# The first FFN's scale loaded ahead of its shift, with the shift of chunk 0 added as bias columns

## The chip, the core and the metric

The kernel runs on one core of one Trainium2 chip. The metric is the device time of one execution in microseconds (us). A change of less than 0.3% (about 3.4 us here) can hardly be told from none. The engines are PE (TensorE, matmuls), DVE (VectorE), ACT (ScalarE), POOL (GpSimd) and SP (SyncE, which only issues DMAs here). In rows, PEld is PE's loading of weights, and SPq, ACTq, POOLq are DMA issues on an engine's queue.

## The reference, cut to what matters

One transformer block on 256 tokens of width 1024 in fp32 (two FFNs around a token mixer), and behind it two further layers with a mixture of experts. Nine vectors of width 1024 (shift, scale and gate for each of three sublayers) come from the condition c. The change touches the beginning only:

```python
cond = silu(c)                                     # 1024
mod = cond @ w_ada + b_ada                         # 1024 x 9216; sh1, sc1, gt1, sh2, ... are its ninths
u = rmsnorm(h, g_norm_ffn1) * (1 + sc1) + sh1      # 256 x 1024
a, b = split(u @ w_ffn1_in)                        # 1024 x 2*2816
h = h + 0.5 * gt1 * ((silu(a) * b) @ w_ffn1_out)   # 2816 x 1024
```

## The kernel before

**Weights.** Every product is made of three fp16 products: weights and tokens are each split into a high and a low fp16 part (whi, wlo; uhi, ulo), and high x high, high x low and low x high are summed (`split_mm`, L752). Weights arrive as fp32 tiles ("units") of 128x2048 in a ring of six slots (`raw`). SP loads them in order (`load`, L562), each once the low part of the unit six before is made; ACT makes the high part (`hi_part`, L445) and DVE the low part (`lo_part`, L470), both three units ahead of PE.

**The first FFN** runs over 11 chunks of 256 hidden columns, three units each: a (the SiLU side), b and o (the rows of the output matrix). PE's `stage1` makes a and b of a chunk: 2 sides x 2 column tiles x 8 input tiles x 3 = 96 matmuls of 256 columns. Then ACT applies SiLU (`chunk`, L1823), DVE multiplies (L2341), both split the hidden rows into fp16 parts (L1825, L2346), and PE adds the chunk before to the output (`down`, 24 matmuls of 512 columns), in output banks that `open_y` (L824) has zeroed with four matmuls. The order within a chunk is: stage1 of chunk c, then down of chunk c-1. Each engine has its own order written out by hand, and semaphores join them. Between its own low parts DVE sums the later modulation blocks, which POOL loads (`ada_block`, L550) in quarters, each when the quarter of the block before has been summed (`ada_sum`).

**The start.** The first modulation vectors are needed before the first FFN. ACT's queue loads the shift's weights (four pieces of 1 MB; four slots of the ring are lent to them), x, and then the scale's weights (L543, `ada_first`). For each, DVE sums six of eight row groups, multiplied by cond (`ada_first_sums`, L2361); PE multiplies the other two directly (`ada_direct`, L1052, fp32 matmuls of one column) and adds up the sums across partitions with a column of ones (`ada_ones`, L1058). x is normalized (ACT L1766, DVE L2285), transposed on PE (L884), multiplied by the scale column and added to the shift column on ACT (`norm_out`, L1816), and split into uhi and ulo by DVE (`norm_split`, L2333 and L2334). DVE's order at this point is: scale sums, low part of unit 0, shift and scale columns (L2502 to L2509), token split, low parts 1 and 2, chunks. Warming matmuls without use (`stay_warm`, L904; five more in L855) stand between PE's small pieces of work.

Of the kernel before, what the change touches and what calls it, by code (L numbers as in the profile page):

```python
# [74 lines left out]
ADA_STARTED = 13  # L75
# [99 lines left out]
def build(nc, a, out):  # L175
    small_d, b1_d, b2_d = a["const_small"], a["const_block1"], a["const_block2"]
    with ExitStack() as ctx:
# [20 lines left out]
        zero8 = sb("zero8", [P, 8])  # L198
        cond = sb("cond", [P, 8])
# [24 lines left out]
        def region(base):  # L224
# [19 lines left out]
        acc_sh3 = area[:, 14336:15360]  # L244
        acc_gt3 = area[:, 0:D]
# [109 lines left out]
        sc3_sum = sem("sc3_sum")  # L355
        ada_in = [[sem(f"ada_in{b}{i}") for i in range(4)] for b in range(2)]
        ada_late = [sem(f"ada_late{i}") for i in range(4)]
        vec_t, cond_made, vec_out, ang_made, sin_made = (
            sem(n) for n in ("vec_t", "cond_made", "vec_out", "ang_made", "sin_made"))
# [5 lines left out]
        b1_in, wpool_in, pool_d, pool_mm, pool_hi, pool_lo = (  # L365
            sem(n) for n in ("b1_in", "wpool_in", "pool_d", "pool_mm", "pool_hi", "pool_lo"))
# [158 lines left out]
        def steps(eng, ph, body):  # L525

            n_pairs = 4
            with eng.Fori(0, n_pairs) as i:
                for j in (1, 2):
                    body(2 * i + j, Unit(ph.u0 + 3 * j - 1, i), j % 2)  # L530
            for c in range(2 * n_pairs + 1, ph.n):
                body(c, Unit(ph.u0 + 3 * c - 1), c % 2)
# [7 lines left out]
        def ada_first(eng, b):  # L540

            for j in (0, 3, 1, 2):
                eng.dma_start(first_w[b][j], w_ada[:, 2 * j:2 * j + 2, b * D:(b + 1) * D]).then_inc(ada_in[b][j], 16)  # L543
# [12 lines left out]
        def _(sp):  # L556
# [28 lines left out]
            def phase(ph):  # L585
                load(Unit(ph.u0), ph.src("a", 0))
                load(Unit(ph.u0 + 1), ph.src("b", 0))
                if ph is ffn1:
                    sp.wait_ge(ada_sum, 6)
                    sp.wait_ge(ada_pe, 1)  # L590

                def step(c, u, par):
                    load(u, ph.src("a", c))
                    load(u + 1, ph.src("b", c))
                    load(u + 2, ph.src("o", c - 1))
                steps(sp, ph, step)
                load(Unit(ph.u0 + 3 * ph.n - 1), ph.src("o", ph.n - 1))
# [40 lines left out]
        def _(pool):  # L638
# [12 lines left out]
            def rope_tables():  # L651
                pool.wait_ge(stack_in, 16 * 20)
                pool.wait_ge(rows_in, 48)
                link(pool.tensor_copy(tr[0], posi))
                link(pool.tensor_scalar(tr[0], tr[0], small[:, C_INVF:C_INVF + 1], None, ALU.mult))
                link(pool.tensor_scalar(tr[1], tr[0], float(1 / TWO_PI), ROUND, ALU.mult, ALU.add))
                link(pool.tensor_scalar(tr[1], tr[1], -ROUND, None, ALU.add))
                for part in (PI_1, PI_2, PI_3):
                    link(pool.tensor_scalar(tr[2], tr[1], -part, None, ALU.mult))
                    link(pool.tensor_tensor(tr[0], tr[0], tr[2], ALU.add))  # L660
                link(pool.tensor_scalar(tr[1], tr[0], float(np.pi / 2), None, ALU.add))
                link(pool.tensor_scalar(tr[2], tr[1], float(np.pi), -TWO_PI, ALU.is_gt, ALU.mult))
# [3 lines left out]
                pool.tensor_scalar(tr[1], tr[1], pi, -pi, ALU.min, ALU.max).then_inc(ang_made, 1)  # L666
# [34 lines left out]
            pool.memset(flag[:, 4:5], 0.0).then_inc(pool_d, 1)  # L701
# [45 lines left out]
        def _(pe):  # L747
# [14 lines left out]
            def stage1(u, ph_banks, norm=None):  # L762
                for side in range(2):
                    pe.wait_ge(lo_made, (u + side).count(1))
                    s_ = (u + side).slot
                    for ft in range(2):
                        for k in range(KT):
                            if side == 0 and ft == 0:
                                norm_tiles(norm, k)
                            w = slice(k * 256 + ft * P, k * 256 + ft * P + P)  # L770
                            last = split_mm(ps[:, ph_banks + side, ft * T:(ft + 1) * T], whi[:, s_, w], wlo[:, s_, w],
                                            uhi[:, k, :], ulo[:, k, :], k == 0, k == KT - 1)
                    last.then_inc(used, 1)
# [77 lines left out]
            def phase(ph, slots, between, q=None):  # L851
                if q is None:
                    open_y()
                    for _ in range(5):
                        pe.matmul(ps[:, 3, :], ident16, zeros16[:, :], start=False, stop=False, skip_group_check=True)  # L855
                    stage1(Unit(ph.u0), 4, 0)
                else:
                    stage1_by_tokens(Unit(ph.u0), q)
                    open_y()

                def step(c, u, par):
# [4 lines left out]
                    stage1(u, 4 + 2 * par)  # L866
# [7 lines left out]
                steps(pe, ph, step)  # L874
# [4 lines left out]
            def transposes(n):  # L879

                for t in range(TT):
                    pe.wait_ge(xn_made, 2 * n + t + 1)
                    for k in range(KT):
                        last = pe.transpose(ps[:, 4 + k // 2, (k % 2) * T + t * P:(k % 2) * T + (t + 1) * P],  # L884
# [160 lines left out]
            pe.matmul(ps[:, 2, 0:16], zeros16[0:1, 0:P], zeros16[0:1, 0:16], start=True, stop=False, skip_group_check=True)  # L1045

            def ada_direct(b, warm=0):
                pe.wait_ge(ada_in[b][3], 16)
                for c in range(8):
                    stay_warm(warm, 1)  # L1050
                    for k in range(2):
                        last = pe.matmul(ps[:, 2, 8 * b + c:8 * b + c + 1], first_w[b][3][:, k, c * P:(c + 1) * P],  # L1052
# [3 lines left out]
            def ada_ones(b, cs):  # L1056
                for c in cs:
                    last = pe.matmul(ps[:, 2, 8 * b + c:8 * b + c + 1], acc1[:, b * D + c * P:b * D + (c + 1) * P],  # L1058
                                     ones[:, 0:1], start=False, stop=True, skip_group_check=True)
                return last  # L1060

# [3 lines left out]
            pe.transpose(ps[:, 0, 0:V_N], vstack[0:V_N, :], small[0:V_N, C_IDENT:C_IDENT + V_N])  # L1065
            pe.transpose(ps[:, 0, P:P + B_N], bstack[0:B_N, :], small[0:B_N, C_IDENT:C_IDENT + B_N]).then_inc(vec_t, 1)
# [76 lines left out]
            pe.wait_ge(pool_d, 1)  # L1143
# [606 lines left out]
        def _(act):  # L1750
# [57 lines left out]
            def norm_out(n, acols, bcols):  # L1808

                for kp in range(4):  # L1810
                    act.wait_ge(xt_made, 4 * n + kp + 1)
                    if kp >= 2:
                        act.wait_ge(u_lo, 4 * n + kp - 1)
                    for i in range(2):
                        k = 2 * kp + i
                        last = act.activation(hreg[:, 512 * (kp % 2) + i * T:512 * (kp % 2) + (i + 1) * T],  # L1816
                                              ps[:, 4 + kp, i * T:(i + 1) * T], ACT.Identity,
# [8 lines left out]

            def gt_row(m, half, bank):
                act.wait_ge(mod_mm, (2, 3, 5, 6, 7, 8)[2 * m + half])
# [3 lines left out]
            def phase(ph):  # L1832
                ahead(Unit(ph.u0), 2)
                chunk(Unit(ph.u0 + 1), ph.g0, 0)

                def step(c, u, par):
                    ahead(u, 4 if ph is ffn2 and isinstance(c, int) and c == ph.n - 1 else 3)
                    chunk(u + 1, ph.g0 + c, par)
                    if isinstance(c, int) and c == 9 and ph is ffn1:
                        gt_row(0, 0, 4)  # L1840
                        gt_row(0, 1, 5)
                        act.wait_ge(ang_made, 1)
# [46 lines left out]
            ada_first(act, 1)  # L1889
# [368 lines left out]
        def _(dve):  # L2258
# [69 lines left out]
            def norm_split(n):  # L2328

                for kp in range(4):  # L2330
                    dve.wait_ge(u_f, 4 * n + kp + 1)
                    uf = hreg[:, 512 * (kp % 2):512 * (kp % 2) + 512].rearrange("p (k n) -> p k n", k=2)
                    link(dve.tensor_copy(uhi[:, 2 * kp:2 * kp + 2, :], uf))  # L2333
                    dve.tensor_tensor(ulo[:, 2 * kp:2 * kp + 2, :], uf, uhi[:, 2 * kp:2 * kp + 2, :], ALU.subtract)\  # L2334
# [8 lines left out]

            def chunk_lo(g, par):
# [3 lines left out]
            def ada_first_sums(b, cuts, ks=range(6)):  # L2348

                for k in ks:  # L2350
                    if k % 2 == 0:
                        dve.wait_ge(ada_in[b][k // 2], 16)
                    edges = cuts if k == 5 else (0, D)
                    if k:
                        dve.wait_ge(ada_sum, 6 * b + k)
# [34 lines left out]
            def phase(ph):  # L2390
                ahead(Unit(ph.u0), 2)
                chunk(ph, 0, ph.g0, 0)
# [85 lines left out]
            ada_first_sums(0, (0, D))  # L2478
            dve.wait_ge(vec_t, 2)
            dve.tensor_copy(vecb[:, :], ps[:, 0, P:P + B_N]).then_inc(dve_step, 1)  # L2480
            n_step[0] += 1
            dve.tensor_copy(vec[:, :], ps[:, 0, 0:V_N]).then_inc(vec_out, 1)
            dve.wait_ge(vec_out, 1)
# [35 lines left out]
            dve.wait_ge(mod_mm, 4)  # L2519
# [479 lines left out]
```

## Time and profile before

| | us |
|---|---|
| median of 3 runs | 1144.24 (1143.15 to 1146.55) |
| span of the profiled execution | 1139.9 |
| PE busy (share of the span) | 1100.7 (97%) |
| DVE busy | 878.2 (77%) |
| ACT busy | 628.9 (55%) |
| POOL busy | 90.0 (8%) |
| mean DMA rate over the span | 239 GB/s |

The span goes from the first to the last instruction of one profiled execution; its own full time isn't listed, and the median of the timed runs lies 4.3 us above the span. PEclk is the granted clock of TensorE as a share of 2.4 GHz. A busy share is a mean over stages with different limits, so what a stage is worth is read from its own rows.

### The profile page before, as it was taken

What the parts mean: (1) busy time and instruction counts of PE and PEld (TensorE: products, weight loads), DVE (VectorE), ACT (ScalarE), POOL (GpSimd) and SP (SyncE); (2) the same over time, 40 slices, a digit from 0 to 9 for tenths busy, and PEclk for the clock granted to TensorE, in tenths of its full rate; (3) what the DMA queues carried; (4) which work ended last, traced back from release to release, by engine and by line L of the source; (5) the groups of instructions that cost most, each with busy time, mean ns of one, the idle gap of its engine ahead of it and who ended that gap; (6) DMA issues with size and microseconds to landing.
All of it is one profiled execution on the core that took longest, in us unless ns stands there. A gap on an engine that the chain in (4) does not pass through costs nothing.

```text
span 1139.9 us, 25157 instructions
## 1 busy us (share of the span) xinstructions
PE 1100.7 (97%) x10832; PEld 843.2 (74%) x10832; DVE 878.2 (77%) x1108; ACT 628.9 (55%) x780; POOL 90.0 (8%) x104
## 2 busy tenths in 40 slices
PE   6999999999999999999999999999989999999996
PEld 5777776688788487777678784877758878587773
DVE  4799799789775885556667757899966785799995
ACT  1654344453456564344466445878755644687872
POOL 1115521061000110000000000000000000000000
PEclk9999999999999999999999999999999999999998
DMA  9999899566644677655555225499994322569991
GB/s 340 372 368 373 277 347 353 174 213 195 212 148 149 209 258 271 221 198 156 159 167 192 77 75 227 160 385 417 414 296 146 139 74 95 239 223 393 416 377 39
DMA packets 134718, 271.95 MB, mean 239 GB/s; under 512 B 9428, under 2 KB 98104, under 8 KB 126296
## 3 DMA queue, kind: packets, MB, share of 16 engines
q1 hardware_dynamic: 124248, 231.79, 57.1%
q0 software_dynamic: 7904, 29.25, 7.3%
q10 hardware_dynamic: 2464, 9.44, 2.2%
q8 instruction: 78, 1.28, 0.5%
q14 instruction: 24, 0.20, 0.1%
HBM read 269.41 MB, written 1.05 MB: 237 GB/s over the span
## 4 chain that ended last, share of the span: by engine, by line
PE 81%; DVE 9%; ACT 4%; DMA 3%; issue 3%; ACTq 0%; DVEq 0%; SPq 0%
PE ps L752 66%; PE ps L1652 3%; DVE wlo L470 2%; DMA area<-in_w_ada_dram 2%; PE ps L1700 1%; PE ps L894 1%; PE ps L1248 1%; PE ps L1278 1%; DVE area L2859 1%; PE ps L912 1%; PE ps L1288 1%; PE ps L1277 1%; ACT area L1803 1%; PE ps L1085 1%; DVE bnst L2298 0%
## 5 line engine op out<-in xcount | busy, mean ns | idle before, releaser
L470 DVE SCALAR_TENSOR_TENSOR wlo<-raw,whi 128x2048 f16<-128x2048 f32 (+4 forms) x212 | 467.0, 2233 | 36.9 <-ACT whi L445 35.8
L445 ACT ACTIVATE whi<-raw 128x2048 f16<-128x2048 f32 (+4 forms) x212 | 385.5, 1849 | 30.3 <-DMA raw<-in_exp_w_gate_up_dram 10.5
L752 PE MATMUL ps<-uhi,whi 128*128 128x256 f16 (+2 forms) x1328 | 329.3, 260 | 2.7 <-DVE ulo L2324 2.4
L752 PE MATMUL ps<-ulo,whi 128*128 128x256 f16 (+2 forms) x1328 | 329.1, 260 | 0.0
L752 PE MATMUL ps<-uhi,wlo 128*128 128x256 f16 (+2 forms) x1328 | 329.0, 260 | 0.0
L752 PE MATMUL ps<-whi,hreg 128*128 128x512 f16 (+1 forms) x656 | 204.0, 380 | 0.0
L752 PEld LDWEIGHTS ps<-area,whi 128*128 128x128 f16 (+2 forms) x2168 | 145.5, 99 | 13.3 <-issue 7.1
L752 PE MATMUL ps<-area,whi 128*128 128x96 f16 (+2 forms) x2168 | 155.0, 210 | 0.0
L752 PE MATMUL ps<-area,wlo 128*128 128x96 f16 (+2 forms) x1084 | 149.4, 210 | 0.0
L752 PEld LDWEIGHTS ps<-uhi,whi 128*128 128x128 f16 (+1 forms) x1328 | 130.1, 98 | 25.3 <-issue 10.7
L752 PEld LDWEIGHTS ps<-ulo,whi 128*128 128x128 f16 (+1 forms) x1328 | 130.0, 98 | 15.2 <-issue 1.9
L752 PEld LDWEIGHTS ps<-uhi,wlo 128*128 128x128 f16 (+1 forms) x1328 | 130.0, 98 | 11.5
L752 PE MATMUL ps<-wlo,hreg 128*128 128x512 f16 (+1 forms) x328 | 124.8, 380 | 0.0
L752 PEld LDWEIGHTS ps<-whi,hreg 128*128 128x128 f16 (+1 forms) x656 | 68.9, 105 | 70.2 <-issue 2.3
L752 PEld LDWEIGHTS ps<-area,wlo 128*128 128x128 f16 (+2 forms) x1084 | 107.3, 99 | 0.0
L2375 DVE SCALAR_TENSOR_TENSOR area<-area,cond 128x512 f32 (+1 forms) x94 | 72.0, 766 | 10.8 <-DMA area<-in_w_ada_dram 7.5
L1823 ACT ACTIVATE hreg<-ps 128x512 f32<-128x512 f32 x22 | 13.1, 598 | 113.1 <-PE ps L752 112.9
L752 PEld LDWEIGHTS ps<-wlo,hreg 128*128 128x128 f16 (+1 forms) x328 | 34.5, 105 | 33.8 <-issue 2.0
L2341 DVE SCALAR_TENSOR_TENSOR hreg<-ps,hreg 128x512 f32<-128x512 f32 x22 | 15.1, 687 | 44.8 <-ACT hreg L1823 44.8
L550 POOL DMA_DIRECT2D area<-in_w_ada_dram x48 | 34.9, 727 | 160.1 <-DVE area L2375 128.4
L1825 ACT ACTIVATE hreg<-hreg 128x512 f16<-128x512 f32 x22 | 13.8, 629 | 57.9 <-DVE hreg L2341 57.9
L2019 ACT ACTIVATE xn<-ps,x 128x128 f32<-128x128 f32 (+1 forms) x48 | 19.8, 417 | 41.9 <-DVE x L2647 24.7
(364 smaller groups left out, 1417.6 us busy)
## 6 DMA issues: line engine op xcount, KB each, us to landing
raw<-in_exp_w_gate_up_dram SPq DMA_DIRECT2D x64, 1024.0 KB, 8.6
raw<-in_w_ffn_in_dram SPq DMA_DIRECT2D x44, 1024.0 KB, 7.0
raw<-in_w_in_dram SPq DMA_DIRECT2D x34, 1024.0 KB, 7.2
area<-in_w_ada_dram POOLq DMA_DIRECT2D x48, 512.0 KB, 7.3
raw<-in_w_ffn_out_dram SPq DMA_DIRECT2D x22, 1024.0 KB, 7.6
raw<-in_exp_w_down_dram SPq DMA_DIRECT2D x22, 1024.0 KB, 9.6
raw<-in_w_out_dram SPq DMA_DIRECT2D x12, 1024.0 KB, 5.1
x<-in_exp_w_down_dram SPq DMA_DIRECT2D x6, 1024.0 KB, 10.0
```

The source lines that it names most:

```text
L445: act.activation(whi[:, u.slot, 0:n], raw[:, u.slot, 0:n], ACT.Copy, scale=SW)\
L470: dve.scalar_tensor_tensor(out=wlo[:, u.slot, 0:n], in0=raw[:, u.slot, 0:n], scalar=SW, in1=whi[:, u.slot, 0:n], op0=ALU.mult, op1=ALU.sub ...
L550: eng.dma_start(aring[:, j, :, :], w_ada[:, 2 * j:2 * j + 2, c0:c0 + ADA_BLOCK]).then_inc(ada_late[j], 16)
L752: last = pe.matmul(o, st, mv, start=start and i == 0, stop=stop and i == 2, skip_group_check=True)
L894: ins = pe.transpose(ps[:, 4 + 2 * t + k // 4, (k % 4) * P:(k % 4 + 1) * P], xn[:, t, k * P:(k + 1) * P], ident)
L912: pe.matmul(o, st[:, k, xs], res_one, start=k % 4 == 0 and i == 0, stop=False, skip_group_check=True)
L1652: last = pe.matmul(ps[0:SLOTS, 6 + n, :], e_whole[i % 4][:, f * SLOTS:(f + 1) * SLOTS], whole[i % 2][:, f * D + n * HALF:f * D + (n + 1) * ...
L1823: act.activation(s_act, ps[:, 4 + 2 * par, :], ACT.Silu, scale=1.0 / S).then_inc(silu_made, 1)
L1825: act.activation(hhi[:, par, :], h_f32, ACT.Copy).then_inc(h_hi, 1)
L2019: last = act.activation(sb2[h % 2][:, SPLIT[t]], ps[:, 2 + h % 2, SPLIT[t]], ACT.Exp, scale=scale_of(h), bias=st[:, 1, t:t + 1], accum_out ...
L2341: dve.scalar_tensor_tensor(out=h_f32, in0=ps[:, 5 + 2 * par, :], scalar=SX / S, in1=s_act, op0=ALU.mult, op1=ALU.mult).then_inc(h_made, 1)
L2375: ins = dve.scalar_tensor_tensor(out=v, in0=w, scalar=cond[:, k:k + 1], in1=v, op0=ALU.mult, op1=ALU.add)
```

## The change

The two first modulation blocks change places: scale first, with x behind the first two of its four pieces, then the shift. Chunk 0 runs on tokens without the shift, in a place of their own (`u0hi`, `u0lo`, in the unused gate rows). Behind chunk 0's 96 matmuls PE now does the shift's direct products and column sums, waits for the shift column and its two fp16 parts (`sh16`), and multiplies them with chunk 0's weights: 96 matmuls of one column into bank 7 (`shift_biases`). ACT adds the results as a bias in chunk 0's SiLU, DVE in its other side (`first_chunk`). A second pass of norm_out and norm_split with the shift makes the tokens of all other chunks. The output banks are opened behind chunk 1's stage1, since the transposed tokens now stay in banks 0 to 3; the shift of 13 to 14 in `ada_sum` moves POOL's first late block behind the shift's last sum. PE's loop of chunks loses its first pair, which is written out.

```diff
-ADA_STARTED = 13
+ADA_STARTED = 14
+        u0hi, u0lo = (gt[:, i, :].bitcast(F16).rearrange("p (k n) -> p k n", k=KT) for i in range(2))
...
+        def ada_first(eng, b, js):
+            c0 = (M_SC1, M_SH1)[b]
+            for j in js:
+                eng.dma_start(first_w[b][j], w_ada[:, 2 * j:2 * j + 2, c0:c0 + D]).then_inc(ada_in[b][j], 16)
... SP, phase
                 load(Unit(ph.u0), ph.src("a", 0))
+                if ph is ffn1:
+                    sp.wait_ge(ada_in[0][2], 16)
                 load(Unit(ph.u0 + 1), ph.src("b", 0))
                 if ph is ffn1:
-                    sp.wait_ge(ada_sum, 6)
+                    sp.wait_ge(ada_sum, 7)
                     sp.wait_ge(ada_pe, 1)
+                    sp.wait_ge(ada_in[1][3], 16)
... PE
+            def shift_biases(u):
+                for side in range(2):
+                    s_ = (u + side).slot
+                    for ft in range(2):
+                        for k in range(KT):
+                            w = slice(k * 256 + ft * P, k * 256 + ft * P + P)
+                            c = 2 * side + ft
+                            last = split_mm(ps[:, 7, c:c + 1], whi[:, s_, w], wlo[:, s_, w], sh16[:, 0, k:k + 1],
+                                            sh16[:, 1, k:k + 1], k == 0, k == KT - 1)
                     last.then_inc(used, 1)
...
                 if q is None:
-                    open_y()
-                    for _ in range(5):
-                        pe.matmul(ps[:, 3, :], ident16, zeros16[:, :], start=False, stop=False, skip_group_check=True)
-                    stage1(Unit(ph.u0), 4, 0)
+                    stage1(Unit(ph.u0), 4, 0, (u0hi, u0lo))
+                    shift_sums()
+                    pe.wait_ge(sh1_made, 2)
+                    shift_biases(Unit(ph.u0))
...
-                    stage1(u, 4 + 2 * par)
+                    if q is None and isinstance(c, int) and c == 1:
+                        stage1(u, 6, 1, None, (bias_out, 1))
+                        pe.wait_ge(h_made, 2)
+                        open_y()
+                    else:
+                        stage1(u, 4 + 2 * par)
...
+            def shift_sums():
+                ada_direct(1)
+                pe.wait_ge(ada_sum, 13)
+                ada_ones(1, range(4))
+                pe.wait_ge(ada_sum, 14)
+                ada_ones(1, range(4, 8)).then_inc(mod_mm, 1)
...
+            transposes(0)
+            pe.wait_ge(diag_made, 2)
+            stay_warm(4, 4)
             pe.wait_ge(ada_sum, 6)
-            ada_ones(0, range(8))
-            pe.wait_ge(diag_made, 2)
-            stay_warm(12, 1)
-            transposes(0)
-            ada_direct(1, 2)
-            stay_warm(5, 1)
-            pe.wait_ge(ada_sum, 12)
-            ada_ones(1, range(4))
-            pe.wait_ge(ada_sum, 13)
-            ada_ones(1, range(4, 8)).then_inc(mod_mm, 1)
-            stay_warm(5, 1)
+            ada_ones(0, range(4))
+            pe.wait_ge(ada_sum, 7)
+            ada_ones(0, range(4, 8)).then_inc(mod_mm, 1)
+            stay_warm(6, 4)
... ACT
+            def first_chunk(u_b):
+                act.wait_ge(used, u_b.count(1))
+                act.activation(bias0[:, :], ps[:, 7, 0:4], ACT.Copy, scale=1.0 / S).then_inc(bias_out, 1)
+                act.wait_ge(bias_out, 1)
+                act.wait_ge(u_lo, 8)
+                for ft in range(2):
+                    c = slice(ft * T, (ft + 1) * T)
+                    last = act.activation(s_act[:, c], ps[:, 4, c], ACT.Silu, scale=1.0 / S, bias=bias0[:, ft:ft + 1])
+                last.then_inc(silu_made, 1)
...
-            ada_first(act, 0)
+            ada_first(act, 0, (0, 3))
             for t in range(TT):
                 act.dma_start(x[:, t, :], a["x"][0, t * P:(t + 1) * P, :]).then_inc(x_in, 16)
+            ada_first(act, 0, (1, 2))
...
-            norm_out(0, acol[:, 0, :], adacols[:, 0:8])
+            norm_out(0, acol[:, 0, :], zero8[:, :])
             for i in range(1, AHEAD):
                 hi_part(act, Unit(i))
+            act.wait_ge(sh1_made, 1)
+            norm_out(1, acol[:, 0, :], adacols[:, 0:8])
             phase(ffn1)
... DVE
-            ada_first_sums(0, (0, D))
+            ada_first_sums(0, range(4))
+            rms_xn(0)
+            ada_first_sums(0, range(4, 6))
...
-            ada_first_sums(1, (0, HALF, D), range(2))
-            rms_xn(0)
-            ada_first_sums(1, (0, HALF, D), range(2, 6))
             lo_part(dve, Unit(0))
...
-            shift_columns(0, ps[:, 2, 0:8], B_SH1)
-            scale_columns(0, ps[:, 2, 8:16], B_SC1, V_G1)
-            norm_split(0)
-            for i in range(1, AHEAD):
-                lo_part(dve, Unit(i))
+            scale_columns(0, ps[:, 6, 0:8], B_SC1, V_G1)
+            norm_split(0, u0hi, u0lo)
+            lo_part(dve, Unit(1))
+            ada_first_sums(1)
+            lo_part(dve, Unit(2))
+            dve.wait_ge(mod_mm, 2)
+            shift_columns(0, ps[:, 6, 8:16], B_SH1)
+            dve.wait_ge(dve_step, n_step[0])
+            dve.tensor_copy(sh16[:, 0, :], adacols[:, 0:8]).then_inc(sh1_made, 1)
+            dve.wait_ge(sh1_made, 1)
+            dve.tensor_tensor(sh16[:, 1, :], adacols[:, 0:8], sh16[:, 0, :], ALU.subtract).then_inc(sh1_made, 1)
+            norm_split(1, uhi, ulo)
             phase(ffn1)
```

## Rows read from the trace of the kernel before

**Rows 1.** Stretches: length, busy us (instructions) of each engine, PEclk, DMA share, GB/s

```profile
70.00:200.00 130.00, 129.82 (x991) 96.92 (x989) 115.18 (x108) 56.28 (x46) 46.70 (x49) 1.00 0.98 342
```

**Rows 2.** Waits of PE, 53 to 200 us: us, times, longest

```profile
PE ps L752 <- issue: 0.2, 1, 0.2
```

**Rows 3.** Timeline of ACT, SiLUs of chunks 0 to 2: start, us

```profile
53.30 0.60 ACT L1823 ACTIVATE hreg<-ps 128x512 f32<-128x512 f32 x1
63.78 0.60 ACT L1823 ACTIVATE hreg<-ps 128x512 f32<-128x512 f32 x1 [2.57 <-PE ps L752]
79.44 0.60 ACT L1823 ACTIVATE hreg<-ps 128x512 f32<-128x512 f32 x1 [5.77 <-PE ps L752]
```

**Rows 4.** Stretches behind the first FFN, sum of 200 to 240 us

```profile
sum 40.00, PE 39.17 PEld 29.94 DVE 30.19 ACT 21.17 POOL 4.15; mean PE 4.90 PEld 3.74 DVE 3.77 ACT 2.65 POOL 0.52
```

**Rows 5.** Chain that ended last, 0 to 60 us: start, us, what

```profile
7.91 25.65 DMA area<-in_w_ada_dram
...
40.11 2.25 PE ps L855 x5
```

**Rows 6.** Timeline of all engines, start of the kernel

```profile
19.76 1.06 ACT L1766 ACTIVATE xn<-x 128x1024 f32<-128x1024 f32 x1 [13.18 <-DMA x<-in_x_dram]
...
33.59 2.73 DVE L2361 SCALAR_TENSOR_TENSOR area<-area,cond 128x1024 f32<-128x1024 f32 x3 [0.85 <-DMA area<-in_w_ada_dram]
...
33.80 1.91 ACT L445 ACTIVATE whi<-raw 128x2048 f16<-128x2048 f32 x1 [9.91 <-DMA raw<-in_w_ffn_in_dram]
```

**Rows 7.** Timeline of DVE, 33 to 56 us

```profile
36.24 2.28 DVE L470 SCALAR_TENSOR_TENSOR wlo<-raw,whi 128x2048 f16<-128x2048 f32 x1
...
38.71 0.17 DVE L2509 TENSOR_TENSOR acol<-acol,vecb 128x8 f32<-128x8 f32 x1
...
40.42 0.69 DVE L2334 TENSOR_TENSOR ulo<-hreg,uhi 128x512 f16<-128x512 f32 x1
...
43.79 0.69 DVE L2334 TENSOR_TENSOR ulo<-hreg,uhi 128x512 f16<-128x512 f32 x1
```

**Rows 8.** DMA issues from 10.5 to 11, and to 130 us: KB, us to landing

```profile
raw<-in_w_ffn_in_dram SPq DMA_DIRECT2D x1, 1024.0 KB, 23.2
...
area<-in_w_ada_dram POOLq DMA_DIRECT2D x20, 512.0 KB, 7.8
```

**Rows 9.** DMA queues, 20 to 32 us: packets, MB, share of 16 engines

```profile
q10 hardware_dynamic: 969, 3.73, 78.4%
q1 hardware_dynamic: 1036, 1.04, 24.7%
```

**Rows 10.** Timeline of PE, warming matmuls

```profile
21.38 5.03 PE L904 MATMUL ps<-zeros,diag 128*128 128x512 f16 x12
...
38.93 1.18 PE L824 MATMUL ps<-zeros 1*128 1x512 f16 x4 [0.17 <-DVE acol L2509]
```

**Rows 11.** Stretches around the two falls of the clock

```profile
39.70:43.10 3.40, 3.40 (x12) 1.44 (x11) 2.95 (x6) 2.99 (x7) 0.15 (x1) 0.50 1.07 386
...
206.60:210.30 3.70, 3.70 (x35) 3.70 (x34) 3.47 (x3) 0.79 (x2) 0.00 (x0) 1.00 0.11 38
210.40:213.70 3.30, 3.30 (x7) 0.88 (x6) 2.93 (x3) 2.31 (x4) 0.00 (x0) 0.50 0.91 305
```

**Rows 12.** Timeline of PE, fp32 matmuls of one column

```profile
9.70 6.96 PE L1052 MATMUL ps<-cond,raw 128*128 128x1 f32 x32 [3.30 <-DMA raw<-in_w_ada_dram]
...
206.58 3.63 PE L1085 MATMUL ps<-small,area 128*128 128x1 f32 x32
```

**Rows 13.** Timeline of PE, first and last of 24 router matmuls

```profile
704.75 0.17 PE L752 MATMUL ps<-whi,uhi 128*128 128x16 f16 x1 [0.49 <-DVE ulo L2326]
...
705.32 0.17 PE L752 MATMUL ps<-whi,ulo 128*128 128x16 f16 x1
```

**Rows 14.** Groups of weight loads: count, busy us, mean ns

```profile
L752 PEld LDWEIGHTS ps<-whi,uhi 128*128 128x128 f16 x176 | 16.7, 98 | 7.5 <-issue 4.3 <-DVE ulo L2326 2.0
```

**Rows 15.** Timeline, POOL's first late block

```profile
36.92 2.93 POOL L550 DMA_DIRECT2D area<-in_w_ada_dram  x4 [31.73 <-DVE area L2361]
```

More of the change, by code:

```diff
@@ L524, in build, with steps @@
         ffn2 = Phase(U_FFN2, FFN_CHUNKS, FFN_CHUNKS, ffn_src(a["w_ffn2_in"][0], a["w_ffn2_out"][0]))
-        def steps(eng, ph, body):
+        def steps(eng, ph, body, ahead_of_loop=0):
             n_pairs = 4
-            with eng.Fori(0, n_pairs) as i:
+            for c in range(1, 2 * ahead_of_loop + 1):
+                body(c, Unit(ph.u0 + 3 * c - 1), c % 2)
+            with eng.Fori(0, n_pairs - ahead_of_loop) as i:
                 for j in (1, 2):
-                    body(2 * i + j, Unit(ph.u0 + 3 * j - 1, i), j % 2)
+                    c = 2 * ahead_of_loop + j
+                    body(2 * i + c, Unit(ph.u0 + 3 * c - 1, i), j % 2)
             for c in range(2 * n_pairs + 1, ph.n):
@@ L760, in norm_tiles, with stage1 @@
                     pe.wait_ge(u_lo, 4 * norm + k // 2 + 1)
-            def stage1(u, ph_banks, norm=None):
+            def stage1(u, ph_banks, norm=None, x16=None, side1=None):
+                xh, xl = x16 or (uhi, ulo)
                 for side in range(2):
                     pe.wait_ge(lo_made, (u + side).count(1))
+                    if side and side1 is not None:
+                        pe.wait_ge(*side1)
                     s_ = (u + side).slot
@@ L771, in stage1 @@
                             last = split_mm(ps[:, ph_banks + side, ft * T:(ft + 1) * T], whi[:, s_, w], wlo[:, s_, w],
-                                            uhi[:, k, :], ulo[:, k, :], k == 0, k == KT - 1)
+                                            xh[:, k, :], xl[:, k, :], k == 0, k == KT - 1)
+                    if x16 is None:
+                        last.then_inc(used, 1)
+            def shift_biases(u):
[7 more added lines that the diff above has]
+                                            sh16[:, 1, k:k + 1], k == 0, k == KT - 1)
                     last.then_inc(used, 1)
@@ L873, in step @@
                         down(u + 2, *hT(1 - par))
-                steps(pe, ph, step)
+                steps(pe, ph, step, 1 if q is None else 0)
                 u, v = Unit(ph.u0 + 3 * ph.n - 2), Unit(ph.u0 + 3 * ph.n - 1)
@@ L1833, in phase @@
                 ahead(Unit(ph.u0), 2)
-                chunk(Unit(ph.u0 + 1), ph.g0, 0)
+                if ph is ffn1:
+                    first_chunk(Unit(ph.u0 + 1))
+                else:
+                    chunk(Unit(ph.u0 + 1), ph.g0, 0)
                 def step(c, u, par):
@@ L2342, in chunk, with first_chunk @@
                                          op0=ALU.mult, op1=ALU.mult).then_inc(h_made, 1)
+            def first_chunk():
+                dve.wait_ge(silu_made, 1)
+                for ft in range(2):
+                    c = slice(ft * T, (ft + 1) * T)
+                    ins = dve.tensor_scalar(h_f32[:, c], ps[:, 5, c], 1.0 / S, bias0[:, 2 + ft:3 + ft], ALU.mult, ALU.add)
+                link(ins)
+                dve.scalar_tensor_tensor(out=h_f32, in0=h_f32, scalar=SX, in1=s_act, op0=ALU.mult, op1=ALU.mult).then_inc(h_made, 1)
             def chunk_lo(g, par):
@@ L2346, in chunk_lo, with ada_first_sums @@
                 dve.tensor_tensor(hlo[:, par, :], h_f32, hhi[:, par, :], ALU.subtract).then_inc(h_lo, 1)
-            def ada_first_sums(b, cuts, ks=range(6)):
+            def ada_first_sums(b, ks=range(6)):
                 for k in ks:
@@ L2352, in ada_first_sums @@
                         dve.wait_ge(ada_in[b][k // 2], 16)
-                    edges = cuts if k == 5 else (0, D)
+                    edges = (0, HALF, D) if k == 5 else (0, D)
                     if k:
-                        dve.wait_ge(ada_sum, 6 * b + k)
+                        dve.wait_ge(ada_sum, 7 * b + k)
                     for c0, c1 in zip(edges, edges[1:]):
@@ L2391, in phase @@
                 ahead(Unit(ph.u0), 2)
-                chunk(ph, 0, ph.g0, 0)
+                if ph is ffn1:
+                    first_chunk()
+                else:
+                    chunk(ph, 0, ph.g0, 0)
                 chunk_lo(ph.g0, 0)
```

61 lines of the change are left out of this document (30 added, 31 removed).

## The prediction

> **What bounds the kernel now.** The table of stretches comes first [rows 1]. Of the 130 us from 70 to 200, inside the first FFN, TensorE (PE) is busy 129.8, VectorE (DVE) 115 and ScalarE (ACT) 56. The list of waits says the same from the other side: between 53 and 200 us PE waits 0.2 us in all [rows 2]. The pace is PE's own arithmetic: the SiLUs of ACT, released by PE, come 10.5 us after each other from chunk 0 to 1 (96 matmuls of 256 columns, 0.109 each) and 15.7 us from then on (24 of 512 columns for the down projection added, 0.22 each) [rows 3]. So nothing inside the first FFN can be made up later: whatever moves PE's first real matmul, or puts work between its chunks, moves the end by as much. Nor is there slack behind it to swallow a delay: from 200 to 240 us PE is busy 39.2 of 40 us [rows 4].
>
> What sets the start? The chain of waits follows the last block of the modulation weights to 33.6 us, its sums, the low part of weight tile 0 (wlo, L470), the scale columns (L2509), and then the opening and five warming matmuls of PE up to 42.36 us [rows 5]. The reader should see that two arrivals meet here. The scale's last sums end at 36.3 us, and the first FFN weights (a0) free ACT's high part (L445) at 33.8 us; DVE does wlo from 36.24 to 38.5, and only then the columns, done at 38.88 [rows 6, 7].
>
> **The change part by part.**
>
> *Scale first.* ACT's queue carried shift (4 MB), x (1 MB), scale (4 MB). The first 5 MB were in at 19.8 us, where the first Square was waiting for x [rows 6]. Now scale and x are these 5 MB, so the scale's last sums (2.7 us) end about 24 us, and with PE's column sums the scale is ready near 30 us (estimate from those rows). That would be 8 us sooner than 38.4. But a0 isn't sooner. It is issued by SP at 10.5 us and took 23.2 us to land [rows 8]; from 20 to 32 us SP's queue (q1) moved 1.04 MB, just a0, beside 3.73 MB of ACT's queue (q10), in about as many packets: 1,036 to 969 [rows 9]. The two share packet by packet, and a0 has packets a quarter as big, so it lands when the block beside it ends. In the new order that block is the shift, as large, in the same place. I take 33.8 us again. SP's new waits change nothing: behind the first (scale in, about 20) stands b0, behind the second (scale summed, shift's second piece in, about 27) a1 and all later loads, and none of them would be served before a0 is through at 32. And on DVE the low part of weight tile 0 still stands ahead of the scale columns, so these wait for a0, scale or no scale: high part to 35.71, low part 2.28 (0.5 us sooner, the sums being done) to 38.0, columns 0.4: 38.4 instead of 38.9. Gain 0.5 us, not 8.
>
> *Start of chunk 0.* The first pair of token tiles was split at 41.1 us, the last at 44.5 [rows 7]; now 40.6 and 44.0. PE no longer issues the opening and five warming matmuls first (the last ended at 42.36 [rows 5, 10]), so it begins at 40.6, at the low clock. In the rows twelve warming matmuls from 21.38 ran 5.0 us at the low level (0.42 each for 512 columns, 1.2 GHz), and behind the opening of 38.9 the clock was at half to 43.1, 4.2 us [rows 5, 10, 11]; at about 4.5 us, half of it lost, 96 x 0.109 + 2.25 us from 40.6 ends at 53.3, against 53.27 before; between 52.5 (rise at 43.1 again) and 53.4. I take 53.0: -0.3 (from -0.8 to +0.1). The added norm output has a bias of zero and costs what it did.
>
> *Shift sums on PE, now behind chunk 0.* These were done while PE had nothing else; now PE does them in order between two chunks. 16 direct products and 8 column sums are 48 records of one fp32 column: 32 such took 3.63 us at the high clock (0.113 each) and 6.96 at the low (0.217) [rows 12]. The clock was still high for the 32 at 206.58 and at half from 210.4 on [rows 11, 12], so I charge 32 x 0.113 + 16 x 0.217 = 7.1 us; bounds 5.4 and 10.4. DVE's own shift sums (six row groups, two of which take 2.73 us [rows 6], the first one less: 7.4 us) start behind the low part of tile 1, at about 47, and end at 54.3, before PE asks at 56.6: nothing. If tile 1 (held until scale is in, landing about 37, its high part due at 42.7 on ACT) were over 5 us late, that cover would go, and each us more would cost one.
>
> *Columns and wait.* PE then waits for the shift column, its fp16 part and the rest: three dependent operations of 0.16 to 0.19 us plus hops [rows 7]: 0.65 us.
>
> *Bias columns.* 4 x 8 x 3 = 96 fp16 matmuls of one column, each with its weights. No such row exists; the nearest, 16 columns, come 0.025 us apart (24 from 704.75 to 705.32, the router) [rows 13]: 2.4 us. At half clock I double it: 4.8. The upper bound takes each load's 98 ns as not overlapped [rows 14]: 9.4. I take 4.8, nearest to that row.
>
> *Second norm.* ACT and DVE take 5.6 us from columns to the last split (38.88 to 44.48 [rows 7]); that runs under the 5 us of bias work and chunk 1's first tiles, which need it pair by pair: nothing. With PE faster it would bind (below). Queued behind it are low parts 3 and 4 and chunk 0's hidden rows: low 3 about 9 us behind the columns, where side 1 of chunk 1 asks at 13; hidden rows done at about 75 us, where PE asks at 79. Covered by 4 us.
>
> *Clock into chunk 1.* PE's long one-column stretch leaves the clock low, and chunk 1 pays half of 4.5 us: 2.25 (1.7 to 2.4).
>
> *Opening the output banks* moves behind chunk 1: four matmuls at 0.22, 0.9 us, on the path.
>
> *POOL.* It waits for ada_sum 14 instead of 13, and the direct products, so its first late block leaves at about 57 instead of 36.9; its pieces land 7.8 us after the issue [rows 8, 15], before DVE wants them, behind chunk 0's hidden rows and three low parts (about 82): nothing. The peeled pair of chunks is PE code only: nothing.
>
> Sum: -0.3 + 7.1 + 0.65 + 4.8 + 2.25 + 0.9 = +15.4 us. The profiled execution's span is 1139.9 us; its own full time isn't listed, and the median of 1144.24 lies 4.3 above the span. So span 1155.3, time 1159.6 us.
>
> **A rule beside the row.** The row is that the clock fell right behind 32 one-column matmuls, while PE counted as busy 3.70 of 3.70 us [rows 11]. The Trainium skill, TensorE: Matmul & The Clock Gate, Part 1, says that the gate follows "how busy the PE has been recently". Taken by itself, with PE busy but for 0.65 us here, it would keep the high clock through the shift work, and the sum would be +10.1. The row speaks against it, but is one fall; rival 1 prices it.
>
> **The rivals.**
>
> 1. *The clock stays high through the shift work.* Sums 5.4 us, biases 2.4; then the second norm binds: last pair 5.6 us behind the column (which comes 0.45 behind the sums), 0.65 for its tiles, 7.85 for the other 72, 0.9 to open, in place of chunk 1's 10.5: +10.4, less 0.3: +10.1, 1154.3 us.
>
> 2. *DVE becomes the bound in chunks 1 and 2.* It gains the second split (4.5 us), the longer first chunk and the shift sums, all ahead of low parts that PE needs. With its hidden rows 4 us later than I have them, each us counts; at 8 us late it is +19.4, 1163.6 us. Against it: DVE is idle about 3 us before the column.
>
> 3. *Not slower: a0 comes early.* If SP's queue were served ahead while ACT's is busy with x, a0 could land by 22 us and chunk 0 start 12 us sooner, which needs the scale columns at 26 as well. Then +15.4 - 12 = +3.4, the edge of what a measurement tells (0.3%); 1147.6 us, and below that if a0 lands before. Against it: the packet counts, and the shift's sums then wait on their own data. Scale readiness at 30 caps the gain at 8.
>
> That the change doesn't do what it says (chunk 0 no sooner) is my forecast itself.
>
> **How the numbers follow.** Forecast 0.66, rival 1 0.17, rival 2 0.11, rival 3 0.06. A change under 0.3% is about what a measurement of this kernel can't tell from none. Rival 3 gives 0.04 to no change and 0.02 to faster; all else is slower, 0.94. The range starts at rival 1 with the earliest start of chunk 0 (-0.5) and half its clock loss (-1.1), +8.5, and ends at the forecast with the biases' upper bound (+4.6) and the latest start (+0.4), +20.4, past rival 2: 1152.7 to 1164.6. It holds the forecast, rival 1 and most of rival 2.
>
> **What would show it.** High part 0 (L445) at about 34 us and columns at about 38.4; PE's first uhi matmul near 40.6 and chunk 0's end near 53; then 48 one-column fp32 records, a gap under 1 us, 96 one-column fp16 ones with PEclk near half; the second SiLU of the first FFN near 79 instead of 63.78, and then 15.7 us a chunk as before. Wrong: a0 landing well before 30, biases at a pace unlike 0.025 to 0.05, or PE waiting for DVE behind chunk 1.

## The result, and the profile after

The change made the kernel slower: 1162.76 us (1161.80 to 1163.64, 4 runs) against 1144.05 (1143.15 to 1146.55), a ratio of 1.0162 [1.0143, 1.0181], or +18.7 us. The spans of the two profiled executions stand further apart, 1161.9 to 1139.9, because that of the kernel before was one of its quicker ones: a run's time lies 1.8 us above its span (1163.64 to 1161.9 here), so it took about 1141.7.

The start went as the rows of before had it. Timeline of ScalarE and VectorE after (start, us, what, idle before and releaser):

```profile
33.31 1.91 ACT L448 ACTIVATE whi<-raw 128x2048 f16<-128x2048 f32 x1 [14.55 <-DMA raw<-in_w_ffn_in_dram]
```
```profile
35.25 2.29 DVE L473 SCALAR_TENSOR_TENSOR wlo<-raw,whi 128x2048 f16<-128x2048 f32 x1 [11.91 <-ACT whi L448]
...
37.65 0.17 DVE L2569 TENSOR_TENSOR acol<-acol,vecb 128x8 f32<-128x8 f32 x1
...
58.12 0.17 DVE L2562 SCALAR_TENSOR_TENSOR adacols<-ps,vecb 128x8 f32<-128x8 f32 x1 [2.02 <-PE ps L1088]
...
63.57 0.69 DVE L2385 TENSOR_TENSOR ulo<-hreg,uhi 128x512 f16<-128x512 f32 x1
...
70.22 0.69 DVE L2401 SCALAR_TENSOR_TENSOR hreg<-hreg 128x512 f32<-128x512 f32 x1
...
148.37 3.12 DVE L2434 SCALAR_TENSOR_TENSOR area<-area,cond 128x512 f32 x4 [7.28 <-DMA area<-in_w_ada_dram]
```

The high part of the first weight tile still starts at 33.3 us and the columns are done at 37.8, though VectorE's scale sums (ended at 22.4) had been over for 15 us [rows 6, 7]. VectorE waits 2.0 us for PE's shift sums, then splits the second norm until 64.3. Chunk 0's hidden rows start at 70.22. The same two places in the kernel before, from VectorE's timeline:

```profile
54.11 0.68 DVE L2341 SCALAR_TENSOR_TENSOR hreg<-ps,hreg 128x512 f32<-128x512 f32 x1
...
132.27 3.12 DVE L2375 SCALAR_TENSOR_TENSOR area<-area,cond 128x512 f32 x4 [7.33 <-DMA area<-in_w_ada_dram]
```

So VectorE is 16.1 us late from chunk 0 on, and it stays so: its wait of 7.3 us for GpSimd's fifth late block stands in both kernels. The 16.1 us are the shift's sums, which before ended ahead of the first split (7.5), the wait for PE (2.0), the shift column and the second norm (6.8) and the added bias (0.9), less 1.1 for the earlier first split. The inserted work on PE, from its timeline:

```profile
52.50 3.63 PE L1082 MATMUL ps<-cond,area 128*128 128x1 f32 x32
56.00 2.08 PE L1088 MATMUL ps<-small,area 128*128 128x1 f32 x16
58.91 0.21 PE L762 MATMUL ps<-sh,whi 128*128 128x1 f16 x2 [0.83 <-DVE sh L2583]
...
61.47 0.16 PE L762 MATMUL ps<-sh,wlo 128*128 128x1 f16 x1
61.49 0.37 PE L762 MATMUL ps<-uhi,whi 128*128 128x256 f16 x1
...
73.50 1.03 PE L850 MATMUL ps<-zeros 1*128 1x512 f16 x4
```

Chunk 2's SiLU starts at 90.33 and chunk 5's at 137.31, each 10.9 us later than before (79.44 [rows 3], 126.42). So the delay that the inserted work makes is 10.9 us, and it stays so for four chunks. The rest comes later. Waits of PE from 53 to 240 us after [rows 2], and stretches (columns as in [rows 1]):

```profile
PE ps L762 <- issue: 4.6, 1, 4.6
PE ps L762 <- DVE sh L2583: 0.8, 1, 0.8
PE ps L762 <- DVE hreg L2405: 0.7, 1, 0.7
```
```profile
57.90:64.70 6.80, 5.97 (x114) 4.99 (x115) 4.97 (x11) 5.60 (x9) 1.47 (x3) 0.52 1.04 379
70.00:200.00 130.00, 129.33 (x992) 96.51 (x991) 113.56 (x107) 56.80 (x43) 44.53 (x46) 1.00 0.92 321
...
207.60:212.20 4.60, 0.06 (x1) 0.02 (x1) 3.75 (x6) 1.69 (x4) 1.44 (x2) 0.89 1.10 349
212.20:218.30 6.10, 6.09 (x30) 4.28 (x31) 5.89 (x7) 5.91 (x5) 1.44 (x2) 0.52 1.06 374
...
228.50:235.40 6.90, 6.90 (x19) 3.27 (x19) 2.60 (x5) 1.31 (x3) 0.00 (x0) 0.52 0.68 224
```

The 0.7 us is a wait for chunk 5's hidden rows, seen in PE's timeline:

```profile
153.61 0.39 PE L762 MATMUL ps<-whi,hreg 128*128 128x512 f16 x1 [0.67 <-DVE hreg L2405]
```

Ahead of chunk 10 PE stands still for 4.6 us, and the clock is at half behind it. Chunk 10's SiLU starts at 225.72 instead of 206.78: +18.9, of which 8.0 is new since chunk 5.

What PE waits for there is in its order: the first matmul of chunk 10 stands behind `pe.wait_ge(gt_out, 2)` (L891), that is, behind two gate rows that ScalarE copies out of the banks to be written (L1874), and in ScalarE's order these stand behind the conversion of chunk 9's hidden rows, which VectorE makes. Timeline of ScalarE, then of PE, there; first the kernel before:

```profile
189.06 0.60 ACT L1823 ACTIVATE hreg<-ps 128x512 f32<-128x512 f32 x1 [3.08 <-PE ps L752]
194.40 0.63 ACT L1825 ACTIVATE hreg<-hreg 128x512 f16<-128x512 f32 x1 [4.74 <-DVE hreg L2341]
194.94 1.07 ACT L1829 ACTIVATE gt<-ps 128x512 f32<-128x512 f32 x2
```
```profile
195.54 0.38 PE L752 MATMUL ps<-whi,hreg 128*128 128x512 f16 x1
196.10 0.27 PE L752 MATMUL ps<-uhi,whi 128*128 128x256 f16 x1 [0.18 <-issue]
```

and after:

```profile
210.51 0.63 ACT L1858 ACTIVATE hreg<-hreg 128x512 f16<-128x512 f32 x1 [7.95 <-DVE hreg L2392]
211.05 1.06 ACT L1874 ACTIVATE gt<-ps 128x512 f32<-128x512 f32 x2
```
```profile
207.28 0.38 PE L762 MATMUL ps<-whi,hreg 128*128 128x512 f16 x1
212.21 0.37 PE L762 MATMUL ps<-uhi,whi 128*128 128x256 f16 x1 [4.55 <-issue]
```

The reader should see that before the change two chains meet here with nothing between them: the gate rows end at 196.0 and PE begins at 196.10. The 0.2 us of [rows 2] is that meeting. The change delays ScalarE's rows, on VectorE's chain, by 16.1 us (194.94 to 211.05), and PE's last matmul ahead of them by 11.7 (195.54 to 207.28: the 10.9 and what was lost at chunk 5's hidden rows). The difference, 4.4, is what the stall adds: 4.55 for the 0.18 of before.

### The profile page after: what moved, and what is told of

Read it like the earlier page. It is cut to its first block, busy times and chain, and to the rows that moved or that the text cites. A ratio compares the mean times of both kernels' runs of the same rounds, so it can differ in the third digit from the quotient of the medians.

```text
span 1161.9 us, 25307 instructions
## 1 busy us (share of the span) xinstructions
PE 1102.1 (95%) x10895; PEld 845.7 (73%) x10895; DVE 883.2 (76%) x1121; ACT 632.5 (54%) x790; POOL 90.2 (8%) x104
## 4 chain that ended last, share of the span: by engine, by line
PE 70%; DVE 13%; ACT 6%; issue 5%; DMA 3%; POOL 2%; SPq 1%; DVEq 0%; ACTq 0%; POOLq 0%
PE ps L762 54%; DVE wlo L473 5%; PE ps L1685 3%; DVE area L2434 2%; DMA raw<-in_w_ffn_in_dram 2%; ACT whi L448 2%; PE ps L1733 1%; PE ps L925 1%; PE ps L1281 1%; PE ps L1311 1%; PE ps L943 1%; PE ps L1321 1%; PE ps L1310 1%; PE ps L1118 1%; DMA area<-in_w_ada_dram 1%
## 5 line engine op out<-in xcount | busy, mean ns | idle before, releaser
L762 PE MATMUL ps<-uhi,whi 128*128 128x256 f16 (+1 forms) x1296 | 322.4, 261 | 7.1 <-issue 4.6
L762 PE MATMUL ps<-ulo,whi 128*128 128x256 f16 (+1 forms) x1296 | 322.2, 261 | 0.0
L762 PE MATMUL ps<-uhi,wlo 128*128 128x256 f16 (+1 forms) x1296 | 322.1, 261 | 0.0
L762 PEld LDWEIGHTS ps<-area,whi 128*128 128x128 f16 (+2 forms) x2168 | 145.5, 99 | 13.3 <-issue 7.4
L762 PEld LDWEIGHTS ps<-uhi,whi 128*128 128x128 f16 x1296 | 127.5, 98 | 29.7 <-issue 14.8
L762 PEld LDWEIGHTS ps<-ulo,whi 128*128 128x128 f16 x1296 | 127.4, 98 | 15.1 <-issue 1.7
L762 PEld LDWEIGHTS ps<-uhi,wlo 128*128 128x128 f16 x1296 | 127.5, 98 | 11.9
```

What stands on the lines that cost most here:

```text
L762: last = pe.matmul(o, st, mv, start=start and i == 0, stop=stop and i == 2, skip_group_check=True)
```

## The experiments

Theory 1: two delays add up, PE's own 10.9 us, and a stall at chunk 10 from VectorE's chain, which had no slack there. The rival (theory 2 in some of the expectations): PE's inserted work alone makes the time. The ratios are to the kernel before, timed beside each run.

**rope_first.** In both kernels VectorE waits 7.3 us for the fifth block of GpSimd's late weights (until 148.37 after, 132.27 before), because GpSimd makes the rope tables (POOL's angle tables) ahead of its issue. Moving them to the start gives VectorE this time back.

```diff
-            pool.wait_ge(ada_pe, 2)
...
+            rope_tables()
+            pool.wait_ge(ada_pe, 2)
             for b in range(ADA_FFN1):
                 ada_block(pool, b)
-                if b == 3:
-                    rope_tables()
```

> The changed kernel with POOL's angle tables made before its first modulation block instead of behind the fourth; the work is the same. Theory 1 (VectorE's order sets the time: its hidden rows of chunk 9 come 16 us later than before, and PE's chunk 10 waits for the gate rows behind them): VectorE's 7.3 us wait for the fifth block goes, PE's 4.55 us stall ahead of chunk 10 and the clock's fall behind it go too, and what is left is PE's own delay of 10.9 us: 1155 us (1153 to 1157). Theory 2 (the work put between PE's chunks 0 and 1 is on the path, as predicted): nothing changes, 1162 to 1163 us.

Measured: 1153.66 us (1151.82 to 1155.67), 1.0099 [1.0073, 1.0125]: 9.1 us below the changed kernel. PE's waits from 53 to 240 us are down to one of 0.7, for the shift column:

```profile
PE ps L760 <- DVE sh L2581: 0.7, 1, 0.7
```

Chunk 10's SiLU is at 216.86, +10.1, as chunk 2's is +10.4. So the late part of the delay is the stall and what the clock did behind it.

**before_rope_first.** The same move in the kernel before.

> The kernel before with POOL's angle tables made before its first modulation block. A control for the move itself. Both theories: PE bounds the kernel before, and its wait ahead of chunk 10 is only 0.18 us, so no change beyond 0.3%: 1143 to 1145 us.

Measured: 1143.79 (1142.01 to 1146.48), 1.0007 [0.9994, 1.0021]. So the tables' place gains nothing by itself: before the change, PE had nothing to wait for but the 0.2 us. (In the profiled execution, where the tables run beside VectorE's first sums, chunk 0's SiLU is 3.0 us later, 56.27 for 53.30, and chunk 10's 2.6; at the end, span 1140.6 for 1139.9, only 0.7 is left, and why is open.)

**before_dve_late and before_dve_late_rope_first.** The direct test of the missing slack: nothing of the change, only VectorE made late, and then the same with the slack given back.

```diff
+                    for _ in range(8):
+                        link(dve.tensor_scalar(xn[:, 1, :], x[:, 1, :], 1.0, None, ALU.mult))
```

> The kernel before, with eight extra element-wise writes (0.75 us each, about 6 us in all, of a tile that nobody else needs then) on VectorE behind chunk 0's hidden rows: nothing of the change is in it. Theory 1 (VectorE has no slack: its delay runs unchanged to chunk 9, whose hidden rows release the gate rows and so the banks that chunk 10's first matmuls wait for, which in the kernel before end within 0.2 us of each other): TensorE stalls 4 to 6 us ahead of chunk 10 and the time rises by 6 to 10 us, to 1150 to 1154. Rival (TensorE alone sets the pace through the chunks and VectorE has slack to take it up): 1144, no change.

> The same eight extra writes, and the rope tables on GpSimd moved ahead of the first adaptive-scale block, which lets block 5's rows land earlier and takes VectorE's wait of 7.3 us near 132 us away. Theory 1: the slack that this gives back is as large as the 6 us put in, so no stall ahead of chunk 10: 1144 (1142 to 1147). Rival (the extra writes cost for another reason than VectorE's lateness at chunk 10): the same 1150 or more as without the move.

Measured: 1150.23 (1146.63 to 1151.73), 1.0062 [1.0045, 1.0079], and 1143.72 (1140.85 to 1147.86), 1.0007 [0.9991, 1.0023]. The extra writes took 5.79 us at 56.33; 140 us later PE stands still as in the changed kernel, between the same two lines. Timelines of VectorE and PE with the writes:

```profile
56.33 5.79 DVE L2400 TENSOR_SCALAR xn<-x 128x1024 f32<-128x1024 f32 x8
```
```profile
196.18 0.38 PE L752 MATMUL ps<-whi,hreg 128*128 128x512 f16 x1
201.10 0.37 PE L752 MATMUL ps<-uhi,whi 128*128 128x256 f16 x1 [4.55 <-issue]
```

ScalarE's gate rows end at 201.01 there, 0.1 us ahead of PE's start, as they do before (196.01) and after the change (212.11). With the tables first PE does not stand still. This is theory 1's mechanism without the change: the rival falls.

**no_bias.** 84 of the 96 bias matmuls left out (the bias columns are then incomplete).

```diff
-                        for k in range(KT):
+                        for k in range(1):
...
-                                            sh16[:, 1, k:k + 1], k == 0, k == KT - 1)
+                                            sh16[:, 1, k:k + 1], True, True)
```

> The changed kernel with the bias columns left out but for one of eight input tiles (12 matmuls instead of 96), so the shift of chunk 0 is incomplete. Theory 1: PE gets 2.2 us ahead, which only makes its stall ahead of chunk 10 longer: 1162 to 1163.5 us. Theory 2: 2 to 5 us less, 1158 to 1161 us.

Measured: 1162.66 (1162.04 to 1163.61), 1.0171 [1.0147, 1.0195]: no change, as theory 1 had it, but not for its reason. PE did not get ahead: it waits 1.6 us for the second norm's splits, a wait that the biases had covered, and chunk 2's SiLU comes at 91.00, with the biases at 90.33. One of its waits from 53 to 240 us:

```profile
PE ps L762 <- DVE ulo L2385: 1.6, 1, 1.6
```

So this run does not part the two theories: neither got the head start of PE that it reckoned with.

**rope_first_no_bias.** The same with the tables first, so without the stall.

> The changed kernel with the rope tables first, and of the 96 one-column matmuls of the shift's biases only the first 12 (the other bias columns are left out, so chunk 0's hidden rows lack their shift). Theory 1: with VectorE's late path out of the way, TensorE's inserted work counts, so the time falls by what these matmuls took, 2 to 3 us below the version with rope tables first: about 1151. Rival (VectorE's second norm still sets the end): no change, 1153.5.

Measured: 1154.21 (1152.20 to 1157.89), 1.0094 [1.0067, 1.0122]: again no gain, so theory 1's expectation missed and the rival's held. PE's longest two waits from 20 to 245 us say why (the first is the one ahead of chunk 0):

```profile
PE ps L760 <- DVE gt L2383: 13.9, 1, 13.9
PE ps L760 <- DVE ulo L2383: 1.7, 1, 1.7
```

PE now waits 1.7 us for the second norm's splits, and the clock is at 0.53 from 56.0 to 66.9, where with the biases it was up at 64.0. Chunk 2's SiLU comes at 91.29, with the biases at 89.86.

**sums_early.** VectorE does four of the shift's six row groups ahead of the low part of weight tile 0, to be ready sooner.

```diff
+            ada_first_sums(1, range(4))
             lo_part(dve, Unit(0))
...
-            ada_first_sums(1)
+            ada_first_sums(1, range(4, 6))
```

> The changed kernel with VectorE's first four row groups of the shift sums ahead of the low part of unit 0, where VectorE is idle for 11.9 us. Theory 1: VectorE's order comes 4.6 us earlier, PE's stall ahead of chunk 10 shrinks from 4.55 to about 0 and the clock doesn't fall there: 1155 us (1154 to 1158). Theory 2: PE asked for these sums 2 us after they were done, so nothing changes, 1162 to 1163 us.

Measured: 1163.33 (1160.83 to 1165.42), 1.0172 [1.0143, 1.0202]: a miss. VectorE was indeed free at 51.4, and then waited for PE, whose sums come behind chunk 0 and in this run met the low clock (4.57 and 3.55 us):

```profile
61.40 0.17 DVE L2563 SCALAR_TENSOR_TENSOR adacols<-ps,vecb 128x8 f32<-128x8 f32 x1 [10.05 <-PE ps L1088]
```

At the high clock the 48 records would have taken 5.4 us [rows 12] and ended near 58.8 (an estimate from their start at 53.39), still 7 us behind VectorE. So VectorE's lateness at this point is handed to it by PE's order; taking its own sums out of the way gains nothing.

**shift_held.** Does the first weight tile land late because its packets share the engines with the shift's? ScalarE issues the shift only when the second tile is in; the tables are first, as above. (The expectation's blocks of tokens are these tiles, the weights of units 0 and 1.)

```diff
-            ada_first(act, 1, (0, 3, 1, 2))
...
             hi_part(act, Unit(0))
+            act.wait_ge(raw_in[1], 16)
+            ada_first(act, 1, (0, 3, 1, 2))
```

> The changed kernel with the rope tables first, and ScalarE issues the shift's four loads only once the second block of tokens has landed. Theory 1 (the first block of tokens lands at 33.5 us because its packets share the 16 DMA engines with the shift's): it now lands near 23, chunk 0 begins on TensorE near 30 instead of 40, chunk 1 ends at 62 to 64, about where it ended before the change, and the time is about 1144 (1142 to 1147). Rival (the tokens' landing does not depend on the shift's load, or the end does not depend on when chunk 0 starts): tokens still near 33, or 1153 in spite of an earlier start.

Measured: 1144.93 (1142.78 to 1151.00), 1.0014 [0.9998, 1.0030]. Timeline of ScalarE, and the chain that ended last (start, us, what):

```profile
23.05 1.91 ACT L448 ACTIVATE whi<-raw 128x2048 f16<-128x2048 f32 x1 [3.92 <-DMA raw<-in_w_ffn_in_dram]
```
```profile
30.84 13.09 PE ps L760 x96
43.93 4.62 PE ps L1080 x32
48.55 3.43 PE ps L1086 x16
```

The tile is in 10 us sooner, chunk 0 starts 9.2 us sooner (30.84; 40.01 in rope_first), and the median falls by 8.7 us: it is the shared landing that held the start. But the shift sums, now from 43.8, take 8.2 us, with the clock at half from 46.0 to 59.3, and chunk 1 ends at 67.9 (the start of the opening), not at 62 to 64 as expected. So only 5.1 of the 9.2 us reach chunk 10 (SiLU at 211.78, 216.86 in rope_first), and the two profiled executions differ by as much (1146.72 and 1151.82); the rest of the 8.7 between the medians is not seen in the traces. The change then costs nothing that can be measured, and gains nothing.

**shift_on_sp and shift_on_sp_columns_first.** An attempt to get below the kernel before: SyncE issues the shift behind the two tiles in its own queue, which takes the issue off ScalarE, and in the second version the columns come ahead of the low part.

```diff
 (SP)   load(Unit(ph.u0 + 1), ph.src("b", 0))
+       ada_first(sp, 1, (0, 3, 1, 2))
 (DVE, second version)
-            lo_part(dve, Unit(0))
...
             scale_columns(0, ps[:, 6, 0:8], B_SC1, V_G1)
+            lo_part(dve, Unit(0))
```

> The version that held the shift back, but its four loads are issued by SyncE, in the same queue behind the first two blocks of tokens' weights, instead of by ScalarE: no wait of ScalarE, and no idle stretch of the DMA engines from 24 to 28 us. Theory 1 (a block in one queue is served in order, so that the weights ahead of the shift keep their landing, and ScalarE's issue of 2.2 us no longer stands ahead of the first norm output): chunk 0 starts 0.5 us sooner on TensorE (30.3), the shift lands 4 us sooner (about 35), and the time is that of shift_held or 1 to 2 us less: 1143 to 1145, no change against the kernel before. Rival (the shift's packets slow the weights in the same queue too): the first block lands at 30 or later and the time is near 1153.

> The same, and VectorE makes the scale columns ahead of the low part of weight tile 0 (2.3 us) instead of behind it. Theory 1: the scale is ready at 24.5, so the norm starts about 2 us sooner, under the low part; chunk 0 starts at about 28.3 on TensorE and the time is 2 us below the version without this move: 1141 to 1143, which would be the first below the kernel before by 0.1 to 0.2 percent. Rival (the start of chunk 0 has stopped counting, since the shift's own sums are what TensorE waits for next): the same time as without it.

Measured: 1146.57 (1142.68 to 1151.15), 1.0028 [1.0013, 1.0044], and 1143.73 (1142.38 to 1146.01), 1.0012 [1.0003, 1.0021]. The first lies above its expectation of 1143 to 1145. The tile's high part starts at 22.97 and 23.01, so SyncE's queue does serve it first. But the second version's columns come only at 26.35, behind PE's sums for them, which end at 26.2 behind transposes and warming matmuls (from 18.98), and the first split at 28.83, behind the low part, against 28.90. Chunk 0 starts at 30.76 and 30.72 and ends at 43.18 and 43.28: no sooner, so the expectation's reason missed. What differs is the clock behind it. The shift's column sums on PE in the one and the other:

```profile
46.68 2.58 PE L1087 MATMUL ps<-small,area 128*128 128x1 f32 x16
```
```profile
46.77 1.95 PE L1087 MATMUL ps<-small,area 128*128 128x1 f32 x16
```

In the second the clock falls later in these sums and is up again sooner in chunk 1 (from 56 to 58 us it is at 1.00, in the first at 0.50), and chunk 2's SiLU is 1.6 us sooner (81.02 for 82.58). Whether the edit or that execution made the clock so is not shown. The other 1.2 us between the medians stay open. No version beat the kernel before.

## Why the prediction was right, and where its working failed

The time lies inside the range and on the forecast's side, 3.2 us above it. That it came so near is luck, for the sum, +15.4, holds two errors of opposite sign: the part it had measured 10.9, and it lacked a part of 8 to 9 (8.0 up to chunk 10; 9.1 is what rope_first takes off the median).

- **The landing of a0** was right: 33.3 for 33.8, columns 37.8 for 38.4. (The scale was ready sooner than the 30 us of the estimate, which rival 3's cap also used: PE's column sums end at 25.5.) From 20 to 32 us the two queues again moved about as many packets (columns as in [rows 9]), and shift_held shows that this sharing is the cause.

```profile
q10 hardware_dynamic: 976, 3.76, 78.9%
q1 hardware_dynamic: 1022, 1.03, 24.6%
```

The Trainium skill, DMA: Bandwidth & Descriptors, "Queues, rings and completion order", says that an engine round-robins between queues packet by packet; the trace agrees.
- **Chunk 0's end** was 52.5 for 53.0: -0.8 for -0.3.
- **Shift sums**: 5.6 for 7.1. The clock fell at 57.9, when they were nearly through. The bounds were right (8.2 in shift_held); the term hangs on when the clock falls.
- **Column wait**: 0.83 for 0.65.
- **Biases**: 2.6 for 4.8. The step "At half clock I double it" failed: 96 in 2.58 us, 0.027 each, at a granted clock of half. The Trainium skill, TensorE: Matmul & The Clock Gate, Part 1, says that the start-to-start time never drops below about 25 ns however few the columns; the trace agrees, and at half clock as well.
- **Clock into chunk 1**: at half from 61.5 to 64.5, so 1.5 for 2.25. **Opening**: 1.0 for 0.9. The six measured terms sum to 10.8; the chunks show 10.9.
- **Rival 1** failed by its condition: the clock fell, behind one-column fp32 matmuls as in [rows 11]. What it says of the second norm is shown by no_bias and rope_first_no_bias: without the biases the norm binds (waits of 1.6 and 1.7 us), so "nothing" held only with their cover.
- **What was missing** is the step "So nothing inside the first FFN can be made up later: whatever moves PE's first real matmul, or puts work between its chunks, moves the end by as much". It took PE for the only chain. VectorE's shift sums and the second norm were put at nothing because PE's next request for each was covered, which was so (chunk 0's hidden rows are done at 72.3, PE asks at 74.5; the prediction had 4 us of cover). But the same work delays VectorE by 16.1 us and PE only by 10.9, and two later meetings have less cover than the difference: PE waits 0.7 us at chunk 5's hidden rows and stands still for 4.6 at chunk 10. GpSimd's late block did cost nothing: VectorE's wait of 7.3 us is the same before and after. Rival 2 had the engine (VectorE), and its 1163.6 us is nearer than the forecast, but it put the place in chunks 1 and 2, where PE waited for nothing but the shift column.
- **The 4.3 us between span and median** was taken as fixed. A run's time lies 1.8 above its span; the rest is that the profiled execution was quicker than the median. So the span rose by 22.0, the median by 18.7.

That the 8.0 us up to chunk 10 are VectorE's is shown by rope_first, which removes them; how they divide is only read: 0.8 with the wait for chunk 5's hidden rows (11.7 less 10.9), 4.4 with the stall, and chunk 10's 96 matmuls, 10.5 us before (196.10 to 206.58), which took 13.3 (212.21 to 225.52), 2.8 more: 8.0. Behind chunk 10 the two profiled executions part by 3.1 us more, with PE at half clock from 228.5 to 235.4; how much of that is the change and how much that execution's clock isn't separated.

## What to carry to other kernels

A wait of 0.2 us on the busiest engine is not slack of everything else: it can be the place where a second chain arrives at the same moment. Before work is put on an engine "with 4 us of cover", follow that engine's delay to every later point where the busy engine waits for it, and check the tightest. And a block that is loaded first is not usable first while the weights it meets share the DMA engines with the next block: here, holding that one back let chunk 0 start 9.2 us sooner.

## What the runs showed of the hardware

- Much of the spread of one kernel's times goes with the granted clock. Executions of the kernel before had spans of 1138.0 us at a mean clock of 0.997 and 1144.6 at 0.991. At half rate, 0.6% of lower mean clock over 1140 us is 6.8 us; the spans differ by 6.6. It is not the whole: at 0.993 they still run from 1140.1 to 1143.3.
- GpSimd's first rope step (256 columns, one scalar per partition) took 4.96 us beside VectorE's low parts (117.39 to 124.2, after) and 1.24 beside VectorE's scale sums (19.71 to 22.85, in rope_first). In before_rope_first, where VectorE was idle from 18.97 to 23.54, it took 0.93 at 21.88. The profile's spans on GpSimd are rough. Timelines of GpSimd after, and in rope_first:

```profile
120.04 4.96 POOL L665 TENSOR_SCALAR gt<-gt,small 128x256 f32<-128x256 f32 x1
```
```profile
21.52 1.24 POOL L663 TENSOR_SCALAR gt<-gt,small 128x256 f32<-128x256 f32 x1
```
